# Hybrid decoder layer: two modulation products and two norms of the second tile in another order

## What was changed

The fourth product (`ada(3)`) moves from the end of the first tile to behind `Q(1, 2)`, and its eviction behind `conv_of(1, 2)`. The fifth (`ada(4)`) moves from ahead of `Q(1, 2)` to behind `W(0, 1)`, directly ahead of the sixth; its PSUM bank is now 2, and its eviction stands behind two scans. The broadcast of G1 stands behind `Q(1, 3)` instead of `Q(1, 2)`, its copy behind `evG(1, 3)`. `n1(2, 0)` and `n1(2, 1)` move one convolution forward each. GpSimd starts the load of w_out later, behind a cast and a copy of the second tile. The waits follow: the first input product of the third tile now waits for the eviction of the fifth product.

```diff
--- before.py
+++ after.py
@@ -331,7 +331,7 @@
         WIDE = {0: 0, 2: 1, 3: 2}
 
         def ada_bank(pi):
-            return {1: 4, 2: 6, 5: 4}.get(pi, 0)
+            return {1: 4, 2: 6, 4: 2, 5: 4}.get(pi, 0)
 
 
         ADA_SLOT = (0, 1, 2, 0, 1, 0)
@@ -416,7 +416,7 @@
                 elif pi == 3:
                     need(a_T, 8)
                 elif pi == 4:
-                    need(v_ada, 4)
+                    need(a_P, 8)
                 elif pi == 5:
                     need(a_P, 8)
                 if pi in (1, 4):
@@ -450,7 +450,7 @@
             def bcast(pi):
 
                 need(v_oh, 1)
-                need(v_ada, {0: 1, 2: 5, 3: 5}[pi])
+                need(v_ada, {0: 1, 2: 4, 3: 4}[pi])
                 if pi == 3:
                     need(a_Z, 4)
                 need(a_bc, WIDE[pi])
@@ -488,8 +488,8 @@
                         else:
                             need(d_t1[i], turned1(k, i))
                     need(a_P, 4 * (k - 1) + (2, 4)[q])
-                    if k == 2 and q == 1:
-                        need(v_ada, 6)
+                    if k == 2:
+                        need(v_ada, 5 + q)
                 else:
                     need(a_gg, 4 * k + q - 1)
                 for half, sg in ((0, p_X), (1, p_B)):
@@ -635,13 +635,13 @@
                 gates(k, 0)
                 if k == 0:
                     shift_in(1)
-                if k == 1:
-                    ada(4)
                 Q(k, 2)
                 if k == 1:
-                    bcast(2)
+                    ada(3)
                 gates(k, 1)
                 Q(k, 3)
+                if k == 1:
+                    bcast(2)
                 if k >= 1:
                     Z(k - 1, 0)
                     Z(k - 1, 1)
@@ -663,13 +663,13 @@
                     Q(1, 0)
                     ada(2)
                     Q(1, 1)
-                    ada(3)
                     continue
                 if k == 1:
                     bcast(3)
                 W(k - 1, 0)
                 W(k - 1, 1)
                 if k == 1:
+                    ada(4)
                     ada(5)
                 W(k - 1, 2)
                 if k < NPT:
@@ -943,14 +943,14 @@
                 tanh(k, 0)
                 evX(k, 2)
                 evG(k, 2)
-                if k == 1:
-                    spread(2, G1)
                 tanh(k, 1)
                 if k >= 2:
                     sq2(k - 2, 2)
                     sq2(k - 2, 3)
                 evX(k, 3)
                 evG(k, 3)
+                if k == 1:
+                    spread(2, G1)
                 if k >= 1:
                     evZ(k - 1, 0)
                     evZ(k - 1, 1)
@@ -1305,14 +1305,18 @@
             conv_of(0, 0)
             ev_bin(1)
             for k in range(NT):
+                if k == 1:
+                    n1(2, 0)
                 conv_of(k, 1)
+                resid(k - 2, 3)
+                if k >= 2:
+                    n1(k + 1, 0)
                 if k == 1:
-                    ev_ada(4)
-                resid(k - 2, 3)
-                if k >= 1:
-                    n1(k + 1, 0)
+                    n1(2, 1)
                 conv_of(k, 2)
-                if k >= 1:
+                if k == 1:
+                    ev_ada(3)
+                if k >= 2:
                     n1(k + 1, 1)
                 conv_of(k, 3)
                 if k == 0:
@@ -1346,6 +1350,7 @@
                 scan(k, 0)
                 scan(k, 1)
                 if k == 1:
+                    ev_ada(4)
                     ev_ada(5)
                 resid(k - 1, 2)
                 mix(k, 0)
@@ -1359,8 +1364,6 @@
                 scan(k, 3)
                 mix(k, 2)
                 mix(k, 3)
-                if k == 0:
-                    ev_ada(3)
             resid(NPT - 1, 3)
             n2(NPT - 1, 0)
             n2(NPT - 1, 1)
@@ -1562,15 +1565,14 @@
                 for q in range(4):
                     decay2(k, q)
                 pool_adds(k, 3)
-                if k == 0:
-                    g.wait_ge(p_ada, 3)
-                    g.dma_start(out=w_out_sb[:].rearrange("p k n -> p (k n)"), in_=w_out).then_inc(d_wout, 16)
                 hstate(k, 0)
                 hstate(k, 1)
                 if k < NPT:
                     xcast(k + 1, 0)
                     tail_c(k + 1, 0)
                 if k == 0:
+                    g.wait_ge(p_ada, 3)
+                    g.dma_start(out=w_out_sb[:].rearrange("p k n -> p (k n)"), in_=w_out).then_inc(d_wout, 16)
                     ada(5)
                 hstate(k, 2)
                 hstate(k, 3)
```

## The program it belongs to

```python
def _layer(x, c, ...):
    mod = jnp.einsum('bd,de->be', jax.nn.silu(c), w_ada) + b_ada
    sh1, sc1, ga1, sh2, sc2, ga2 = jnp.split(mod[:, None, :], 6, axis=-1)
    h = _rms(x, g_pre1) * (1 + sc1) + sh1
    u = jnp.einsum('btd,de->bte', h, w_in)
    xb = u[..., :LRU_W]; gb = u[..., LRU_W:2 * LRU_W]; pb = u[..., 2 * LRU_W:]
    xc, new_conv = _causal_dwconv(xb, conv_buf, w_conv, b_conv)
    hr, h_last = _rglru(xc, h0, w_a, b_a, w_i, b_i, lam)   # gates, then a scan over time
    lru_out = hr * jax.nn.gelu(gb)
    pz, new_pool = _multiscale_pool(pb, pool_buf, pos0)
    ...                                                    # pz times w_pool and pool_scale
    m = jnp.einsum('bte,ed->btd', jnp.concatenate([lru_out, pz], axis=-1), w_out)
    x = x + ga1 * _rms(m, g_post1)
    h2 = _rms(x, g_pre2) * (1 + sc2) + sh2
    up = jnp.einsum('btd,df->btf', h2, w_up)
    upc, new_ffn = _causal_dwconv(up, ffn_buf, w_fconv, b_fconv)
    f = jax.nn.gelu(upc[..., :D_FF]) * upc[..., D_FF:]
    f = jnp.einsum('btf,fd->btd', f, w_down)
    x = x + ga2 * _rms(f, g_post2)
```

## Baseline

| what | before |
|---|---|
| median of three runs | 852.8 us |
| profiled execution, its own time | 853.22 us |
| its span on the slowest core | 851.7 us |
| spans of the eight cores | 842.1 to 851.7 us |
| TensorE busy | 736.0 us (86%) |
| VectorE busy | 531.4 us (62%) |
| ScalarE busy | 450.5 us (53%) |
| GpSimd busy | 257.4 us (30%) |
| TensorE busy, 118 to 136 us | 14.66 of 18 us, granted clock 0.91 |
| TensorE busy, 136 to 152 us | 15.60 of 16 us, granted clock 1.00 |
| TensorE busy, 152 to 158 us | 3.16 of 6 us, granted clock 0.77 |
| TensorE busy, 345 to 680 us | 332.96 of 335 us, granted clock 1.00 |

### One profiled run, no edit

The page is one execution under the profiler, slowest core; times in us unless marked ns, Lnnn a source line. Parts: engine busy times, 40 slices in busy tenths (PEclk is TensorE's granted clock), DMA queues, the critical chain, the costliest instruction groups (busy, mean ns, idle before and its releaser), DMA issues.

```text
span 851.7 us, 12973 instructions; the slowest of 8 cores (842.1 to 851.7 us)
## 1 busy us (share of the span) xinstructions
PE 736.0 (86%) x3800; PEld 345.5 (41%) x3800; DVE 531.4 (62%) x809; ACT 450.5 (53%) x860; POOL 257.4 (30%) x315
## 2 busy tenths in 40 slices
PE   0169689898969373999999999999999999999996
PEld 0034324233424231454454545445454444444442
DVE  0024594398896858398888888888888832322232
ACT  3025944778888374377666666665666621111211
POOL 2001262254836432044434434434434310000000
PEclk9978799899989698899999999999999999999999
DMA  9999959454928147733436422121210262233221
GB/s 195 172 168 210 211 108 175 54 177 107 264 104 199 61 118 183 146 81 52 79 70 125 91 44 40 25 51 25 42 35 2 50 210 99 100 130 117 99 99 74
DMA packets 58533, 93.52 MB, mean 110 GB/s; under 512 B 29632, under 2 KB 38220, under 8 KB 57440
## 3 DMA queue, kind: packets, MB, share of 16 engines
q0 software_dynamic: 10848, 35.52, 24.9%
q1 hardware_dynamic: 47064, 55.56, 22.1%
q10 hardware_dynamic: 552, 1.62, 0.6%
HBM read 101.87 MB, written 19.53 MB: 143 GB/s over the span
## 4 chain that ended last, share of the span: by engine, by line
PE 72%; DMA 7%; issue 6%; DVE 6%; ACT 6%; POOL 1%; another core or an unknown queue 1%; DVEq 0%; ACTq 0%; POOLq 0%; SPq 0%
PE ps L599 37%; PE ps L622 18%; DMA sb_stage<-w_ada 4%; PE ps L497 4%; PE ps L560 4%; PE ps L434 2%; DMA sb_xn<-xp 2%; PE ps L478 1%; DMA sb_wu<-w_up 1%; PE ps L613 1%; PE ps L432 1%; DVE sb_rt L1218 1%; PE ps L540 1%; DVE sb_mixT L1205 1%
## 5 line engine op out<-in xcount | busy, mean ns | idle before, releaser
L599 PE MATMUL ps<-sb_h2raw,sb_wu 128*128 128x512 bf16 (+1 forms) x1760 | 335.9, 353 | 2.0 <-ACT sb_h2raw L747 1.7
L599 PEld LDWEIGHTS ps<-sb_h2raw,sb_wu 128*128 128x128 bf16 x1760 | 166.2, 97 | 171.2 <-issue 6.0
L1514 POOL TENSOR_TENSOR sb_fT<-sb_acc 128x510 bf16<-128x510 f32 (+1 forms) x110 | 122.4, 1113 | 220.4 <-ACT sb_acc L896 169.8
L1263 DVE SCALAR_TENSOR_TENSOR sb_acc<-ps,sb_vecs,sb_acc 128x510 f32<-128x510 f32 (+1 forms) x220 | 142.6, 667 | 55.0 <-ACT sb_acc L892 55.0
L892 ACT ACTIVATE sb_acc<-ps,sb_beff,sb_vecs 128x510 f32<-128x510 f32 x176 | 133.7, 779 | 72.7 <-PE ps L599 72.2
L1267 DVE SCALAR_TENSOR_TENSOR sb_acc<-ps,sb_vecs,sb_acc 128x510 f32<-128x510 f32 (+1 forms) x220 | 136.4, 661 | 0.1
L622 PE MATMUL ps<-sb_wdA,sb_fT 128*128 128x512 bf16 x576 | 126.9, 379 | 0.0
L1279 DVE SCALAR_TENSOR_TENSOR sb_rt<-ps,sb_stats,sb_G 128x1024 f32<-128x1024 f32 x16 | 20.5, 1283 | 110.6 <-ACT sb_stats L702 110.6
L622 PEld LDWEIGHTS ps<-sb_wdA,sb_fT 128*128 128x128 bf16 x576 | 56.4, 98 | 68.0
L903 ACT ACTIVATE sb_rt<-ps 128x1024 f32<-128x1024 f32 x16 | 16.4, 1024 | 121.9 <-PE ps L622 121.9
L497 PE MATMUL ps<-sb_hT,sb_w_in_sb 128*128 128x512 bf16 (+1 forms) x320 | 72.3, 389 | 4.5 <-ACT sb_gg L813 2.4
(11 more groups left out here) (179 smaller groups left out, 782.2 us busy)
## 6 DMA issues: line engine op xcount, KB each, us to landing
sb_stage<-w_ada POOLq DMA_DIRECT2D x6, 2048.0 KB, 59.2
sb_wu<-w_up POOLq DMA_DIRECT2D x22, 512.0 KB, 5.3
sb_x1l<-x1scr SPq DMA_DIRECT2D x17, 512.0 KB, 4.0
yp<-sb_x1l SPq DMA_DIRECT2D x16, 512.0 KB, 2.9
sb_xn<-xp SPq DMA_DIRECT2D x11, 512.0 KB, 8.9
sb_wdA<-w_down POOLq DMA_DIRECT2D x3, 1536.0 KB, 14.0
sb_xr<-xp SPq DMA_DIRECT2D x8, 512.0 KB, 5.0
x1scr<-sb_xr SPq DMA_DIRECT2D x8, 512.0 KB, 6.9
```

The source lines that it names most:

```text
L599: ins = pe.matmul(ps[:, u_bank(n) + h, 0:N], lhsT=wu[:, j % 4, kk, h, :], rhs=h2T[:, kk, c0:c0 + N], start=(kk == 0), stop=(kk == 7))
L1263: c[h] = ch.inc(v.scalar_tensor_tensor(out=a, in0=u_ps(n, h, 1), scalar=v_ffn(h, j, 1), in1=a, op0=ALU.mult, op1=ALU.add))
L1514: g.tensor_tensor(out=fT[:, j, c0:c0 + N], in0=acc[:, n % 3, 0, 0:N], in1=acc[:, n % 3, 1, 0:N], op=ALU.mult).then_inc(g_f, 1)
```

## Expected

The prediction took TensorE to set the pace once ScalarE stopped standing for the loads. The broadcast 4.4 us sooner, less 1.85 us for the fifth product, gave 2.5 us gained: 850.3 us, likely between 846.8 and 853.8 us.

## On the chip

The edit cost 0.80% of the run time.

The changed kernel takes 859.59 us (median of 4 runs, 858.11 to 860.12), the kernel before 852.36 us beside it (4 runs). The ratio is 1.0080 with a 95% interval of 1.0064 to 1.0096: about 7 us slower, where 850.3 us was forecast. Executions in which the cores of one die showed a lower clock and took some per cent longer, as there were in the later comparisons, are left out of the ratios.

The account below looks back on a forecast made before the run.

Parts of the forecast that it names:

- The norms sooner: Second tile: taking the fifth product and its 3.10 us weight wait away lets the norms free the row buffers earlier.
- The loads sooner: Second tile: both loads of input rows, which begin once the norms free their buffers, issued some 7 to 9 us sooner.
- ScalarE no longer stands: Second tile: ScalarE was expected not to stand for the input rows ahead of its evictions; TensorE then sets the pace.
- the third broadcast 4.4 us sooner: The broadcast that began at 154.84 us was estimated at about 150.4 us, 4.4 us sooner.
- The fifth product gives back 1.85 us: Behind the broadcast, the moved fifth product was to take back 1.85 us of the 4.4 us gained.
- The wait of the third tile's first input product for the fifth product's eviction: Third tile's start: a new wait for an eviction behind a scan ending at 178.4 us, to cost under a microsecond.
- Nothing is lost in later tiles: Later tiles repeat their own chain, so the whole 2.5 us gain was to last to the end.
- The later start of the sixth product's load: Slow-side risk: load starts 4 to 5 us later; if 8 us longer, TensorE stands some 7 us, 857 us; slower 0.08.

## Afterwards

### Why the prediction was wrong

The forecast was 850.3 us (846.8 to 853.8), 2.5 us gained; measured were 7 us lost, ratio 1.0080 (1.0064 to 1.0096).

- **The norms sooner: right. The loads sooner: the step that failed.** The prediction said that both loads of input rows would be issued 7 to 9 us sooner, because the norms that free their buffers move forward. Counted from the second tile's start the norms did come 8.5 and 11.8 us sooner (means of the cores), but the first load was issued 2.2 us later than before and the second only 4.2 us sooner, and they landed 1.3 and 1.4 us later. SyncE takes its queue in order, and ahead of the loads it saves the fourth modulation row, which waits for an eviction that the change puts behind a convolution of the second tile. I had read the wait in front of the load in the chain (the norm) and not what else stood in that queue. With the save put behind the loads and nothing else altered, the ratio was 0.9990 instead of 1.0080: 7.7 us.
- **ScalarE no longer stands, the third broadcast 4.4 us sooner: fell with it.** ScalarE stood 5.30 us on the slowest core, and the broadcast started 1.1 us later. With the save behind the loads ScalarE did not stand, and the broadcast came 3.4 us sooner than before the change.
- **The fifth product gives back 1.85 us: right in size (1.7 us), wrong as a balance.** The prediction counted the product and its wait as time that TensorE gains ahead of the broadcast. It had been taken off a place where it cost next to nothing, since TensorE had to stand for the same loads afterwards in any case: moved alone in the kernel before, it made the kernel slower by 0.68% (0.48 to 0.88), and the third broadcast started only 0.3 us sooner.
- **No term for the clock.** TensorE stood 4.6 us ahead of the third broadcast instead of 1.1 us (mean of the cores). Before, seven of eight cores had a granted clock of 1.00 (2.4 GHz) in the broadcast; after, six of eight had 0.50 to 0.66, most of it or all at 1.2 GHz. The broadcast took 3.1 instead of 2.1 us and the two output products 9.1 instead of 7.7 us, 2.4 us together. In the two kernels that had the save behind the loads, TensorE stood 0.1 us at most on the mean, the clock was 1.00 in the broadcast on every core, and the two stretches took 1.9 and 7.1 us or less. By the Trainium skill, "TensorE: Matmul & The Clock Gate", What's actually happening, a monitor sets the clock by how busy TensorE has been recently; the cores here agree with that on the whole, the longer standing going with the lower clock.
- **The wait of the third tile's first input product for the fifth product's eviction: under a microsecond was said, 1.0 us measured.** With that eviction ahead of the scans it went away.
- **Nothing is lost in later tiles: not so.** With the save behind the loads, 1.6 us were gained at the third tile's second gates, 0.7 us at the fourth tile's last gates and 0.2 us at the end. So even with the loads as forecast the kernel was no faster than before, ratio 0.9990 (0.9973 to 1.0007), where the forecast of 2.5 us would be 0.9971.
- **The later start of the sixth product's load was the way feared to the slow side.** It did not happen: the load took 26.5 us on the slowest core instead of 31.6 us, and the product never waited for it. The loss was in the queue beside it.

The main cause of the measured outcome: the input loads that set the third broadcast landed no sooner, held in SyncE's queue behind the save of the fourth row (7.7 us by the experiment that moves only the save), while the change moved work of TensorE out of the time in which it stands for them into the stretch where TensorE sets the pace. With the save behind the loads and the fifth product back at an early place the same kernel had a ratio of 0.9958 (0.9943 to 0.9974), faster than before. So moving the norms forward was sound once the save no longer stood ahead of the loads; moving the fifth product behind the broadcast was not.

Shown are the queue's order, the price of the fifth product's place once the loads are early (2.7 us by the ratios, whose intervals meet; 2.0 us by the gates), and the wait for its eviction (1 us). The price of the clock is read from stretches, not from a run that alters the clock alone; 14 discarded products, put where TensorE stands ahead of the broadcast, gave no time back. Between the fourth tile's gates and the first down product the changed kernel lost another 1.4 us, for a reason that is not shown.

### What to carry to other kernels

When something is moved forward to free a buffer, read the whole queue of the engine that issues the transfer, not only the wait in front of it: an order that was harmless becomes the releaser as soon as one of its items is moved back. Work that fills the time in which an engine has to stand anyway costs next to nothing (0.3 us here for 1.7 us of work and a wait for weights); moved behind the stand it costs its full length, and here the longer stand went with a lower clock on top. So before moving work off a wait, ask what ends the next wait on the same engine, and whether that comes sooner too.

### What the runs showed of the hardware

A load issued sooner did not land as much sooner while two loads of 2 MB (as they land in the on-chip buffer) were in flight, on the mean of the cores. In the kernel before with the fifth product moved alone, the two loads of input rows were issued 3.9 and 6.3 us sooner and landed when they had before, to 0.1 us. With the save put behind them in the changed kernel they were issued 10.7 and 7.6 us sooner and landed 9.0 and 6.0 us sooner. By the Trainium skill, "DMA: Bandwidth & Descriptors", Queues, rings and completion order, each DMA engine goes round among the queues it has work for. That fits the two large loads growing from 26.5 and 31.9 us to 27.4 and 33.7 us on the mean when the small ones began 3.9 and 6.3 us sooner; no run here shows the order of packets.

In one and the same execution of the changed kernel with 14 discarded products ahead of the third broadcast, that broadcast and the two output products behind it took 8.8 us on a core that had stood 2.15 us and 13.6 us on one that had stood 4.04 us, with the same instructions at a granted clock of 1.00 and 1.00 against 0.50 and 0.70.
